# Casts of feed-forward weights in 4096-byte packets, output weights loaded later, and a new order of steps

**Profiler page.** The page is one execution under the profiler, slowest core; times in us unless marked ns, Lnnn a source line. Parts: engine busy times, 40 slices in busy tenths (PEclk is TensorE's granted clock), DMA queues, the critical chain, the costliest instruction groups (busy, mean ns, idle before and its releaser), DMA issues.

```text
span 1475.6 us, 34982 instructions; the slowest of 8 cores (1454.5 to 1475.6 us)
## 1 busy us (share of the span) xinstructions
PE 1282.6 (87%) x11792; PEld 975.3 (66%) x11792; DVE 603.8 (41%) x1267; ACT 858.5 (58%) x1846; POOL 232.9 (16%) x253
## 2 busy tenths in 40 slices
PE   3537777267989998999999999999999999999977
PEld 1435565155857776786878677867776777757756
DVE  3414246152573455446434624352434434242122
ACT  3337564253556567566756775667576766766512
POOL 2112211032003102200310031003100130003103
PEclk9968898598999999999999999999999999999999
DMA  7997989965635563563455344524443243417795
GB/s 199 157 77 118 117 113 114 158 164 177 219 115 178 193 185 120 175 203 117 148 175 175 102 149 159 177 87 149 144 149 126 91 136 128 129 64 246 198 279 208
DMA packets 96410, 225.69 MB, mean 153 GB/s; under 512 B 40560, under 2 KB 47344, under 8 KB 95728
## 3 DMA queue, kind: packets, MB, share of 16 engines
q1 hardware_dynamic: 73904, 199.16, 42.8%
q0 software_dynamic: 22336, 24.30, 14.8%
HBM read 235.99 MB, written 28.52 MB: 179 GB/s over the span
## 4 chain that ended last, share of the span: by engine, by line
PE 73%; DMA 11%; ACT 5%; issue 5%; DVE 4%; another core or an unknown queue 2%; SPq 1%; POOL 0%; ACTq 0%; DVEq 0%; POOLq 0%
PE bank L759 15%; PE bank L778 15%; PE bank L660 7%; PE bank L678 7%; PE bank L661 7%; PE bankM L516 4%; PE bankM L585 4%; DMA wr<-wff_bf 3%; DMA V<-cckv 3%; DMA x_in<-xp_all 2%; PE bankM L529 2%; PE bankM L583 2%; DMA stg_in<-w_in 2%; PE bankM L497 1%
## 5 line engine op out<-in xcount | busy, mean ns | idle before, releaser
L1004 ACT ACTIVATE PT<-bank 128x512 bf16<-128x512 f32 x576 | 334.8, 596 | 139.4 <-PE bank L661 103.1
L1491 POOL TENSOR_TENSOR hid<-rl 128x512 bf16<-128x512 f32 (+1 forms) x144 | 151.1, 1051 | 753.2 <-ACT rl L1043 544.1
L759 PE MATMUL bank<-xn2T,wr 128*128 128x256 bf16 x2048 | 247.6, 275 | 23.9 <-DMA wr<-wff_bf 13.0
L778 PE MATMUL bank<-wr,hid 128*128 128x256 bf16 x2072 | 253.9, 275 | 10.3 <-DMA wr<-wff_bf 8.1
L678 PEld LDWEIGHTS bank<-V,PT 128*128 128x128 bf16 x2176 | 166.4, 98 | 124.0 <-issue 7.9
L660 PE MATMUL bank<-qlatT,KT 128*128 128x512 bf16 x544 | 207.0, 381 | 42.0 <-ACT PT L1006 32.1
L759 PEld LDWEIGHTS bank<-xn2T,wr 128*128 128x128 bf16 x2048 | 196.0, 98 | 53.7 <-issue 29.7
L778 PEld LDWEIGHTS bank<-wr,hid 128*128 128x128 bf16 x2072 | 198.7, 99 | 37.0 <-issue 12.9
L678 PE MATMUL bank<-V,PT 128*128 128x129 bf16 x2176 | 210.7, 220 | 3.1 <-ACT PT L1004 2.9
L661 PE MATMUL bank<-qrT,krT 128*128 128x512 bf16 x544 | 206.9, 380 | 0.0
L1043 ACT ACTIVATE rl<-bank 128x512 f32<-128x512 f32 x128 | 76.5, 598 | 129.3 <-PE bank L759 129.0
(11 more groups left out here) (188 smaller groups left out, 1787.3 us busy)
## 6 DMA issues: line engine op xcount, KB each, us to landing
wr<-wff_bf SPq DMA_DIRECT2D x259, 512.0 KB, 4.0
x_in<-xp_all SPq DMA_DIRECT2D x33, 512.0 KB, 4.4
wff_bf<-w_ffn POOLq DMA_DIRECT2D x16, 1024.0 KB, 16.3
wt<-wff_bf SPq DMA_DIRECT2D x29, 512.0 KB, 8.2
x<-xp_all SPq DMA_DIRECT2D x16, 512.0 KB, 4.9
y_own<-ff_sb SPq DMA_DIRECT2D x16, 512.0 KB, 3.1
stg_in<-w_in SPq DMA_DIRECT2D x8, 720.0 KB, 6.2
V<-cckv POOLq DMA_DIRECT2D x16, 256.0 KB, 7.0
```

Of the source, the lines that this page charges most:

```text
L759: ins = pe.matmul(out[:, f2 * n:(f2 + 1) * n], w[:, ch, f2 * 128:(f2 + 1) * 128], t.xn2T[:, ch, 0:n], start=ch == 0, stop=ch == 7)
L778: ins = pe.matmul(out[:, tt * 256:(tt + 1) * 256], t.hid[:, fc, tt * 128:(tt + 1) * 128], w[:, fc % 8, :], start=fc == 0 and tt == 0, stop ...
L1004: act.activation(t.PT[u % 3][:, 0:n], src, AF.Exp, scale=ATTN_SCALE).then_inc(s["s_P"], 1)
L1491: pool.tensor_tensor(t.hid[:, 2 * i:2 * i + 2, 0:n], r, r, ALU.mult).then_inc(s["s_hid"], 1)
```

**Timings so far.**

| | before |
|---|---|
| time, median of 3 runs (lowest to highest) | 1476.65 us (1476.44 to 1477.38) |
| the profiled execution's own time | 1477.11 us |
| its span, slowest core (core 3) | 1475.6 us |
| spans of the 8 cores | 1454.5 to 1475.6 us |
| TensorE busy | 1282.6 us (87%) |
| TensorE busy, 60 to 120 us | 29.57 of 60 us |
| TensorE busy, 120 to 260 us | 108.62 of 140 us |
| TensorE busy, 260 to 300 us | 9.49 of 40 us |
| TensorE busy, 600 to 1200 us | 590.07 of 600 us |
| granted TensorE clock, 260:280 and 280:300 us | 0.63, 0.60 |
| wo_mla and w_out_lru, issue to landing | 27.7 and 55.4 us |
| x_in, issue to landing, median of the whole run | 4.4 us |
| x (residual), issue to landing, in the first 330 us | 43.3 us |

**Computes.**

```python
xn = rms_norm(x, g_pre_mix)
proj = einsum('btd,dc->btc', xn, w_in)
x_lru, gate, c_q, c_kv, k_r = split(proj, ...)
h, h_last = rglru(causal_conv(x_lru, ...), h0, ...)
y_lru = h * gelu(gate)
q_lat = einsum('bthn,rhn->bthr', q_nope, w_uk)
o_lat = mla_attend(q_lat, q_rope, ckv_all, krope_all, ...)
o_mla = einsum('bthr,rhv->bthv', o_lat, w_uv)
mix = einsum('btc,cd->btd', concat([y_lru, o_mla]), w_out)
x = x + rms_norm(mix, g_post_mix)
hid = relu(einsum('btd,df->btf', rms_norm(x, g_pre_mlp), w_up))
ff = einsum('btf,fd->btd', square(hid), w_down)
x = x + rms_norm(ff, g_post_mlp)
```

**Patch.** The rows of `wff_bf` in HBM get a pitch of 2112 elements, of which 2048 are used, so that neighbouring rows (4096 bytes) no longer touch. The loads of `wo_mla` and `w_out_lru` move from the start to behind the issue of two later cache quarters. `PLAN` is replaced; it has the same number of each letter. The first "c" comes after 54 attention steps (before: 22), the last "c" after 86 (before: 96); the first "w" stands at place 309 (before: 310).

```diff
 PLAN = (
-    "aaaaaaaaaaaaaaaaaaaaaaababafabbbbbbfaaaaaaaaaafbaaffaffafaafaffbaafbbfbffbffbfbfffafacaffbbfbabfbfbfffffcfffabffabccbcaf"
...
+    "aaaaaaaaaaaaaaaaaaaaaafaaaffaffffafaffffffffffaaafafafaaaafffffffffffffffffaaaaabbbffbbbbbbbbbfafbfabfbbbaabababbbfbbb"
...
 )
...
-    t.wff_bf = nc.dram_tensor("wff_bf", [32, 128, 2048], BF16, kind="Internal").ap()
+    t.wff_bf = nc.dram_tensor("wff_bf", [32, 128, 2112], BF16, kind="Internal").ap()[:, :, 0:2048]
...
         cache_load(0)
         cache_load(1)
-        pool.dma_start(out=t.wo_mla[:], in_=t.w_out[512:1024, :].rearrange("(h v) n -> v h n", v=64)).then_inc(s["d_wout"], 16)
         cache_load(2)
-        pool.dma_start(out=t.w_out_lru[:], in_=t.w_out[0:512, :].rearrange("(c p) n -> p c n", p=128)).then_inc(s["d_wout"], 16)
...
             if n + 3 < 16:
                 cache_load(n + 3)
+            if n == 4:
+                pool.dma_start(out=t.wo_mla[:], in_=t.w_out[512:1024, :].rearrange("(h v) n -> v h n", v=64)).then_inc(s["d_wout"], 16)
+            elif n == 6:
+                pool.dma_start(out=t.w_out_lru[:], in_=t.w_out[0:512, :].rearrange("(c p) n -> p c n", p=128)).then_inc(s["d_wout"], 16)
             if n % 2:
                 cast(n // 2)
```

More of the change, by code:

```diff
@@ L130 @@
-    "fwffwff",
-    "mwmwwmwmwwwmmwwwwwwwmwwwmmmmwwmmmwwwwwwwwwwwwwwwwwwwwwwwwwwwwwwwwwwwwwwwwwwwwwwwwwwwwww",
+    "aaaaaaaaaaaaaaaaaaaaaafaaaffaffffafaffffffffffaaafafafaaaafffffffffffffffffffaaaaabbbffbbbbbbbbbfafbfabfbbbaabababbbfbbb"
+    "bbaaabbfffafaffabfcabaffaafaffafaabfafcbcbfaacbaacfcbfffcfaffcffcffcfafcffcafffbcafbfffccfcmcmffbffffffffbbbaffff",
+    "ambmmmmafbmamaammaaafbbmabfmmaaabfbbfaf",
+    "aaabaaamammmbaaffabmmmmfmamfaaafmfmmmwwabbwbfwbbbwabbwafbwawaabfbf",
+    "baawbabawabawaamwaambwfmaamwammwfmamfwffwwwwbaawmamwwawbfmwmwbwbwwwmwmwbwwbbbbwbwaawabwwwbfafwbaaawwaabbbwwawawwaafawwff"
@@ new lines @@
+    "ffaf",
+    "awmmffmamabfmbmamamfffammafabmbmffmfbfmwbfbwfbwaaawbbwfabwbafaawfbbfwbabaf",
+    "waawaamwabawmmaambfwammambawmffwffwmmfbwwwbfwwfbmwawmwfaawwbbwwwbbmfbwmwwaawwbaabfwwbfawabawfabwawffwbwabwwwwwabwaafwawf"
+    "fffafwf",
+    "fmfmfmfaamfbammmafmffafammfamfmfammffbbwfbfwfbbwbffwaaaawffbwbbffwaaffbbwf",
+    "aaambwabbawaamwbawafmwffmaaawmamwfmfmwfbfwmwfwwwfbammfwwwffwbwfbbwwfwfawaawwbfbbfwwwmwmwbwmbaawbawffwwawbbaabffabwafabww"
+    "wwawaffwabffawffaaff",
+    "ffmmfamaambffbmmmfffaafmmfamaffmmffmffambbfwfbfwbfbwbffwaaawbaffwabfabfwffabwfbawaffwabbawawbfafbbwf",
@@ new lines @@
+    "aafwammmffwfmaafwmwmwafmwbfwwmfmmwfwawaaafmwbbffwwbwfwbbfwbfbwwffabafbwwafwawmbfwwffwawfmfwwbwfwmaabbwafafwwfwbfaafwwfaf"
+    "ffbawffafaf",
+    "fmffmmfmaaaafbammmfffmfmaaffmfabfmmffmffmbbwbffwfbbwbffwaaafawafbfwaffwfafawbffwbfafwbfbabfwbfbfawffbaafwff",
+    "aammffwmffambaawfafmmwbffwffwmffawwfmamfawmfawfwbbwmffwmwwmbmffbbwbbwwwwffafafwwwwafwffbbwffaawbwffbawwwabafbwwwffawfwff"
+    "baabwfwfafffawffafaf",
+    "mfffmmfamafammaaffbmffmbffmafafmfffmamfmfmfwffbbfwfbfwfbbwbffwaaaawffabaawffwffafafwaawfbbaffbwbffbwbffwffwbffwaffwff",
@@ new lines @@
+    "abwafwfmbfwfammamaffwmambwfwamfmwfaffwffamwwafwffmbffbmwwwfwbfmfmffmwffwbbwbwwffwbffwffwffbbwaafafbwwafwwfabawfabfbwfwff"
+    "afafwfaaffbwawfffbaffafwaf",
+    "ffmffmaamfmafmmfbafmfamffbfffmffmaafmfmffmfafmwffwffbbfwfbfwfbbfwffbwffaaaffwfbfwaabbffwffwbfafawffbaawbffaabfbfwffabffa"
+    "wfafaf",
+    "mffwmfmffawfmfaamfwwffbwmffwamffwabfmafwwmfmfwamffwmwaffmmfwffwbbffbwwwffbbbwffbwaffwbffbwfwaffwawwffwffbwabwwffaawffwff"
+    "aabfwafbwfwffbaaffwbwafffaffwafaf",
+    "mfmffmmbffmmffmmffffmfmffffmmmmffwffwffwffwffwffwbffwffbbwbffwfbwffwffbwffbwffbwffwfbfwfbfwffwffwbfwfbbwfwwbffwfbfwwffff"
@@ L132 @@
+    "wff",
+    "bmmwwwmmwwwwwwmwmmwwwwwwmmwmmwmwmmwwwwwwwwwwwwwwwwwwwwwwwwwwwwwwwwwwwwwwwwwwwwwwwwwwwwwwww",
 )
```

**Estimate beforehand.** Before 330 us TensorE idles on loads while transfer engines are over 90% busy; behind 500 us TensorE is 98% busy. Gains of 20 (x_in) and 12 (V) less 5 (later casts) make 27 us: 1450 us, range 1430 to 1472.

**Outcome.** Change in run time: +0.67%.

| | before | changed |
|---|---|---|
| median time | 1477.38 us | 1486.69 us |
| ratio to before, 95% interval | | 1.0067 (1.0049 to 1.0085) |
| the profiled execution's own time | 1477.11 us | 1486.37 us |
| its span, slowest core | 1475.6 us (core 3) | 1484.8 us (core 4) |
| TensorE busy | 1282.6 us | 1281.8 us |

The change made the kernel about 9 us slower. Ratios compare undisturbed executions only; medians are over all of them.

The account below looks back on a forecast made before the run.

Parts of the forecast that it names:

- The new order spreads the combination steps to match: New PLAN, before 330 us: combination steps spread to match the later output-weight loads; no microseconds of its own in the sum.
- x_in falls towards 4.4 us and most of the 28.3 us go, I count 20: TensorE's softmax-tile stall: the 36.17 us x_in load falls towards its 4.4 us median, gaining 20 of 28.3 us.
- Both of its premises: Transfer engines serve queues packet by packet (an if); padded rows forbid merging, so cast packets write 4 KB, about a fifth.
- the 22 KB of the prediction: Cast queue's packet size before the change: 7.34 MB in 336 packets, 22 KB each, against 1.9 KB for the other queue.
- the unnamed wait of 24.78 us: Chain of waits after x_in: 24.78 us on an unnamed queue, taken for residual load x, median landing 43.3 us.
- Waits for V lose half, 12 us: TensorE's waits for cached keys: output-weight loads moved behind later cache quarters free the queue, gaining 12 of 25.7 us.
- Casts finish later, I take 5 us back: Transfer engines already over 90% busy, so casts finish later and the 11.64 us wait for wr may grow: 5 us lost.
- The rival (1488 us): Five times as many cast packets cost full engines more; up and down weights 15 us late, TensorE stalls; slower 0.13.

**Why the prediction was wrong.**

It forecast 1450 us; the time was 1486.69 us, 0.67% above before instead of 1.8% below. The main cause is the new table of steps, and most of it the earlier part. With padding on and the output weights loaded at the start in both, the kernel with the old table took 1457.96 us and the one with the new table 1487.8 us (ratios to before 0.9942, 0.9907 to 0.9977, and 1.0135, 1.0074 to 1.0195). With the first 228 steps alone put back to the old order, the ratio fell from 1.0135 to 0.9986 (0.9963 to 1.0008), by some 22 us.

Step by step:

- **"The new order spreads the combination steps to match": the step that failed.** The prediction gave the new table no term in its sum, and the table alone costs 1.9%. It packs the recurrence steps of two tiles together, with few attention steps between. A cache quarter can be loaded only when attention has freed its buffer, and the casts are issued in between. The four attention products that free one buffer had been done in 3 us (107.85 to 110.85); the next four, with recurrence steps between them, were done only at 129.39 us, and only one quarter was issued between 112.84 and 153.83 us. GpSimd's own small recurrence steps ahead of the issue account for some 3 us of each delay. The transfer engines ran out of work: their share in 140 to 160 us fell from 1.04 to 0.46. TensorE's busy time there fell from 14.49 to 6.98 us, as it waited for the recurrence itself. As the stretch from 60 to 280 us is otherwise nearly filled by transfers, the queue stayed behind. The last cast started at 351.0 us instead of 324.9 (mean of the cores). With the first 228 steps back, the share in this stretch was 1.08 against 0.18, and the last cast started 23.6 us earlier. That it is the packed recurrence steps, and not another difference among those 228 steps, is read from the timelines; it was not isolated by a run. The later part of the table costs some 0.6% (ratio 0.9986 against 0.9923, 0.9897 to 0.9949, with the last casts equally late in the old table); by what is open.
- **"x_in falls towards 4.4 us and most of the 28.3 us go, I count 20": right mechanism, wrong size, and nothing of it in the whole.** Both of its premises show in the runs. The two queues took turns by packet: 90 to 94 packets before and 532 to 532 after in the same 20 us. And without the padding the casts went in 512 packets of 32768 bytes, with it in 4096 of 4096 bytes (the 22 KB of the prediction are a mean with small ones in it); a turn of the cast queue took 4.45 us before and 0.60 us after. The two x_in loads of this stretch took 14.1 and 18.5 us instead of 36.2 and 62.0. But the prediction took the unnamed wait of 24.78 us for the residual x, and it was the second x_in (ScalarE waited 24.91 us for it). The wait for x was hidden behind: x landed 2 us later. With x_in early it came to light. Small stores and table loads stand ahead of x in the same queue, and each of their packets waits its turn beside the cast packets (532 to 532): x's first packet started 30.4 us after its issue. So x took 38.89 us, and VectorE waited for it in order. With the padding alone the stall was 19.3 instead of 28.3 us and the kernel 0.58% faster (ratio 0.9942), some 9 us where 20 were counted. In the changed kernel x was issued 16 us later than with the padding alone, and the stall was 29.7 us.
- **"Waits for V lose half, 12 us": right for the wait, unproven for the time.** They fell from 25.7 to 10.2 us, and with the output weights back at the start they were 25.1 us. The ratio was then 1.0135 instead of 1.0067, some 10 us, but the intervals overlap, and the times are 1487.8 and 1486.69 us.
- **"Casts finish later, I take 5 us back": too small.** TensorE's waits for wr in the whole run, 13.0 us in the up and 8.1 us in the down products before, became 22.9 and 13.5 us, 15 us more. With the last three casts issued at their old places, the first was 13.1 us and the ratio 1.0003. Yet the same late places in the old table, with the padding, cost nothing (ratio 0.9923). So late casts hurt only together with the new table. How the two act together stays open.
- **The rival (1488 us) had the time and the late weights, but not the reason.** It blamed the larger number of cast packets. In 260 to 280 us the casts moved 2.05 MB against 1.97, and the padding alone made the kernel faster. That its time was so near is luck.

As differences of the ratios told above, which add up by the way they are formed: padding -0.58%, later part of the table +0.44%, earlier part +1.49%, output weights moved -0.68% (not resolved); together +0.67%. Only the first, and the sum of the two parts of the table (+1.93%), compare kernels that were measured beside each other; the rest crosses sets of executions, between which the kernel before itself differed by up to 10 us.

**What to carry to other kernels.**

- Where a load may start only when a step has freed its buffer, the distance between such steps in the order is the distance between the loads: here the four products that freed a buffer were done at 129.39 us, and the quarter went out at 132.42. Give a new order of steps a term of its own in the sum, and look where it leaves the queue without work.
- When an engine issues transfers behind its own compute, compare the time of the issue with the time at which the buffer came free. Here the engine's idle time was 18.01 us and its own step's part of it 3 us.
- Before you count a wait as gained, look what lands next. Here x landed 2 us behind the x_in that was blamed.
- Smaller packets in a bulk queue helped the other queue only per packet: x_in, with few ahead of it, took 14.1 us instead of 36.2, and x 38.89 us behind many. Count what stands ahead of the load that matters: here 532 small packets, 0.11 MB, took as many turns as 532 packets of the casts, 2.05 MB.
- When a stage is nearly filled by transfers, look for idle transfer time in it, and for what it costs at its end. Here the share fell from 1.04 to 0.46 in 140 to 160 us, and the last cast started at 351.0 us instead of 324.9, far from where the time was lost.

**What the runs showed that was not expected.**

- A cast from HBM to HBM between unbroken rows went in packets of 32 KB (1.97 MB in 90 packets, among them 30 under 512 B), and 64 elements of padding per row made them 4 KB (501 in 532). The rate hardly changed: 1.97 and 2.05 MB in 20 us.
- The residual x took about as long to land with 4 KB cast packets (38.89 us) as with 32 KB ones (36.8 us with the padding taken back), in two different ways. With 32 KB packets the two x_in loads had SyncE's turns until 280 us, and the small stores, the tables and x all went through from 280 to 287 us, as the casts ended. With 4 KB packets x_in was through by 245 us, and the small packets had the turns until 281 us.
